# The last up block of the last regular expert job on partitions 0 to 63, in eight transfers, summed in two halves

## The edit

The up block with k = 7 of job 7 takes twice its room in the ring: partition p of the first 64 holds row p and, behind it, row p + 64. It is fetched by eight transfers, each of eight partitions four apart and both of their rows. A small transfer copies the tokens' values that belong to rows 64 to 127 to partitions 0 to 63 (`x_upper`). TensorE sums the block in two halves of 64 rows, with a matmul for each half and strip, so that it gives twice as many matmuls as before. The blocks behind it lie 3584 floats further on in the ring.

```diff
--- before.py
+++ after.py
@@ -68,6 +68,8 @@
 XW = [2048, 1536]
 ROWS = 4
 UP_TAIL = 3
+HALF = P // 2
+LANES = 8
 
 
 
@@ -137,6 +139,11 @@
     return 1024 * ROWS if step[0] == "d" else sum(XW)
 
 
+def narrow(j, o, jobs):
+
+    return isinstance(j, int) and (j, o) == (jobs - 1, 15)
+
+
 def plan_ring(job, jobs, straddle=True):
 
     pieces, freed_by, before, at = [], [], [], 0
@@ -144,7 +151,7 @@
         pieces.append([])
         freed_by.append([])
         for o, step in enumerate(job):
-            size = block_floats(step)
+            size = block_floats(step) * (2 if straddle and narrow(j, o, jobs) else 1)
             if not straddle and at + size > RING:
                 at = 0
             here = [(at, min(at + size, RING))] + ([(0, at + size - RING)] if at + size > RING else [])
@@ -347,6 +354,7 @@
         turned_rows = view(o_flat, 768, GROUPS_X, KD, GROUP)
         hidden0_t = view(memT[:, :, :].rearrange("p k n -> p (k n)"), 0, GROUPS_X, slab(0) // GROUP, GROUP)
         hidden1_t = view(rvg[:, :, :, :].rearrange("p a t n -> p (a t n)"), 0, GROUPS_X, slab(1) // GROUP, GROUP)
+        x_upper = view(memT[:, :, :].rearrange("p k n -> p (k n)"), 1536, GROUPS_X, GROUP)
         slot_of = sb("slot_of", [P, NT, 8])
         job_row = sb("job_row", [P, JOBS_MAX + 1])
         slot_now = sb("slot_now", [P, 2, NT, 2])
@@ -463,6 +471,7 @@
         ffn_hid = Signal(sem("ffn_hid"), units)
         ffn_tr = Signal(sem("ffn_tr"), units)
         x_scaled = sem("x_scaled")
+        upper_moved = sem("upper_moved")
         first_x_act = sem("first_x_act")
         first_x_dve = sem("first_x_dve")
         y_copied_act = sem("y_copied_act")
@@ -521,7 +530,7 @@
 
         def transfers(j, o):
 
-            return 0 if by_row(j, o) else len(PIECES[j][o])
+            return 0 if by_row(j, o) else len(PIECES[j][o]) * (P // (2 * LANES) if narrow(j, o, E) else 1)
 
         def expert_in(j, o):
 
@@ -702,6 +711,9 @@
                         sp.wait_ge(groups_full, needs[1])
                 else:
                     sp.wait_ge(expert_used, expert_done(*FREED_BY[j][o]))
+                if narrow(j, o, E):
+                    load_narrow(e, o, j)
+                    return
                 if by_row(j, o):
                     for n in range(ROWS):
                         to = ring_at(j, o, n * D)
@@ -711,6 +723,17 @@
                 for lo, hi in expert_pieces(j, o):
                     sp.dma_start(ring[:, lo:hi], expert_source(e, o)[:, at:at + hi - lo]).then_inc(expert_landed[o], 16)
                     at += hi - lo
+
+            def load_narrow(e, o, j):
+
+                (lo, hi), = expert_pieces(j, o)
+                at, col = JOB[o][1] * P, "gu".index(JOB[o][0]) * F
+                sp.wait_ge(x_scaled, j)
+                sp.dma_start(x_upper[0:HALF, :, :], x_t[HALF:P, :, JOB[o][1], :]).then_inc(upper_moved, 16)
+                for base, i in [(base, i) for base in (0, HALF // 2) for i in range(HALF // 2 // LANES)]:
+                    rows = slice(base + i, base + HALF // 2, HALF // 2 // LANES)
+                    source = moe_w_gu[0, bass.ds(e, 1), at:at + P, col:col + F].rearrange("a (h p) n -> p (a h) n", h=2)[rows, :, :]
+                    sp.dma_start(ring[rows, lo:hi].rearrange("p (h n) -> p h n", h=2), source).then_inc(expert_landed[o], 16)
 
             def opening_needs(o):
 
@@ -2712,6 +2735,15 @@
 
                 which, k = JOB[o]
                 dst = (gate_banks if which == "g" else up_banks)[g][v]
+                if narrow(j, o, E):
+                    at, cols = ring_at(j, o, 0), slice(0, slab(v))
+                    for h in range(2):
+                        w = ring[0:HALF, at + h * F + v * 4 * UNIT:at + h * F + v * 4 * UNIT + slab(v) * STRIPS].rearrange(
+                            "p (b q c) -> p q b c", q=STRIPS, c=GROUP * ROWS)
+                        rows = x_upper[0:HALF, g, :] if h else x_t[0:HALF, g, k, :]
+                        for q in range(STRIPS):
+                            ins = pe.matmul(dst[rows_of(q), cols], rows, w[:, q, :, :], start=False, stop=(h == 1))
+                    return ins
                 b, hi = 4 * v, 4 * v + slab(v) // P
                 while b < hi:
                     at = ring_at(j, o, b * UNIT)
@@ -2744,6 +2776,8 @@
                     for o in range(D0 - UP_TAIL, D0):
                         if v == 0:
                             pe.wait_ge(expert_landed[o], expert_in(j, o))
+                            if narrow(j, o, E):
+                                pe.wait_ge(upper_moved, 16)
                         for g in range(groups):
                             ins = up_products(j, o, g, v)
                         if v:
```

## The program it belongs to

```python
def swiglu(h, w_gu, w_down):
    g, u = jnp.split(h @ w_gu, 2, axis=-1)
    return (jax.nn.silu(g) * u) @ w_down

def moe_ffn(h, router_w, w_gu, w_down):
    logits = (h @ router_w).astype(jnp.float32)
    top_val, top_idx = lax.top_k(logits, TOP_K)
    top_w = jax.nn.softmax(top_val, axis=-1)
    gate = jnp.sum(jax.nn.one_hot(top_idx, N_EXPERTS, dtype=jnp.float32) * top_w[..., None], axis=-2)
    gate = gate.astype(h.dtype)
    out = jnp.zeros_like(h)
    for e in range(N_EXPERTS):
        out = out + gate[..., e:e + 1] * swiglu(h, w_gu[e], w_down[e])
    return out
```

## The kernel as it stood

| | |
|---|---|
| time, median of 3 runs | 1841.4 us (1840.83 to 1841.71) |
| the profiled execution's own time | 1841.84 us |
| its span in the profile | 1839.8 us |
| TensorE matmuls busy | 1789.2 us, 97% of the span |
| mean granted TensorE clock | 0.997 |
| VectorE busy, ScalarE busy | 804.1 us (44%), 578.3 us (31%) |
| read from HBM | 523.88 MB |
| transfer rate in most of the second half of the span | 425 to 426 GB/s |

### One profiled run, no edit

One profiled execution on the slowest core, in us unless ns is written; L12 is line 12 of the kernel. 1 busy time (PEld: TensorE's weight loads), 2 busy tenths in 40 slices (PEclk: granted clock), 3 DMA queues, 4 the chain that ended last, 5 costly groups with the idle time before them and its releaser, 6 DMA issues.

```text
span 1839.8 us, 29825 instructions
## 1 busy us (share of the span) xinstructions
PE 1789.2 (97%) x13056; PEld 1101.4 (60%) x13056; DVE 804.1 (44%) x1132; ACT 578.3 (31%) x786; POOL 61.9 (3%) x160
## 2 busy tenths in 40 slices
PE   8999999999999999999999999999999999799987
PEld 7888788888888888778888433333323333233322
DVE  6877777655555677776774311101011010101002
ACT  6666654554434445674453100000000000000001
POOL 5300000000000021000000000000000000000000
PEclk9999999999999999999999999999999999999999
DMA  8445565455555555456556999999999999999996
GB/s 296 154 159 160 160 183 183 146 175 186 188 197 190 167 180 164 138 161 189 178 187 243 426 394 414 428 425 425 426 426 426 426 426 425 426 425 426 426 426 277
DMA packets 128946, 526.87 MB, mean 286 GB/s; under 512 B 7656, under 2 KB 31792, under 8 KB 105392
## 3 DMA queue, kind: packets, MB, share of 16 engines
q1 hardware_dynamic: 128288, 524.66, 74.7%
q10 hardware_dynamic: 528, 0.29, 0.1%
HBM read 523.88 MB, written 1.05 MB: 285 GB/s over the span
## 4 chain that ended last, share of the span: by engine, by line
PE 87%; DMA 11%; DVE 1%; ACT 0%; issue 0%; SPq 0%; DVEq 0%; ACTq 0%
PE bank L2722 21%; PE bank L2259 14%; PE bank L2261 14%; PE bank L2260 14%; DMA ring<-in_moe_w_gu 9%; PE bank L2765 7%; PE bank L2651 3%; PE bank L2772 3%; DMA ring<-in_moe_w_down 2%; PE bank L2307 2%; PE bank L2649 2%; PE bank L2827 1%; PE bank L2325 1%; PE bank L2347 1%; PE bank L2813 1%; PE bank L2675 0%
## 5 line engine op out<-in xcount | busy, mean ns | idle before, releaser
L2722 PE MATMUL bank<-ring,o_buf 128*32 128x512 f32 (+2 forms) x5320 | 492.3, 528 | 23.8 <-DMA ring<-in_moe_w_gu 23.8
L2259 PE MATMUL bank<-w_hi,stat 128*128 128x512 f32 (+1 forms) x1168 | 458.0, 392 | 0.3 <-DVE low_in_place L2194 0.3
L2260 PE MATMUL bank<-low_in_place,stat 128*128 128x512 f32 (+1 forms) x1168 | 452.9, 388 | 0.0
L2261 PE MATMUL bank<-w_hi,stat 128*128 128x512 f32 (+1 forms) x1168 | 452.8, 388 | 0.0
L1400 DVE TENSOR_TENSOR low_in_place<-raw,w_hi 128x2048 fp32r<-128x2048 f32 (+1 forms) x161 | 367.4, 2283 | 132.1 <-ACT w_hi L926 131.7
L2722 PEld LDWEIGHTS bank<-ring,o_buf 128*32 128x32 f32 x5320 | 170.5, 110 | 346.5 <-issue 301.0
L926 ACT ACTIVATE w_hi<-raw 128x2048 fp32r<-128x2048 f32 (+1 forms) x161 | 305.8, 1904 | 216.8 <-DMA raw<-in_dense_w_gu 55.6
L2259 PEld LDWEIGHTS bank<-w_hi,stat 128*128 128x128 f32 x1168 | 219.6, 188 | 49.9 <-issue 6.0
L2261 PEld LDWEIGHTS bank<-w_hi,stat 128*128 128x128 f32 x1168 | 219.5, 188 | 45.2
L2260 PEld LDWEIGHTS bank<-low_in_place,stat 128*128 128x128 f32 x1168 | 219.7, 188 | 42.7
L1963 DVE TENSOR_TENSOR heads_t<-bank,heads_t 128x512 f32<-128x512 f32 (+1 forms) x32 | 18.4, 615 | 343.2 <-PE bank L2722 343.2
(11 more groups left out here) (346 smaller groups left out, 1294.3 us busy)
## 6 DMA issues: line engine op xcount, KB each, us to landing
ring<-in_moe_w_gu SPq DMA_DIRECT2D x118, 1792.0 KB, 31.6
ring<-in_moe_w_down SPq DMA_DIRECT2D x55, 2048.0 KB, 32.5
raw<-in_w_in SPq DMA_DIRECT2D x55, 1024.0 KB, 4.9
raw<-in_dense_w_gu SPq DMA_DIRECT2D x28, 1024.0 KB, 5.1
raw<-in_w_xkv SPq DMA_DIRECT2D x16, 1024.0 KB, 5.3
raw<-in_dense_w_down SPq DMA_DIRECT2D x14, 1024.0 KB, 5.0
raw<-in_w_branch SPq DMA_DIRECT2D x8, 1024.0 KB, 5.1
raw<-in_w_branch SPq DMA_DIRECT2D x16, 512.0 KB, 6.2
```

The lines of the kernel that those rows point to most:

```text
L2259: pe.matmul(dst, x_hi, wh, start=start, stop=False)
L2260: pe.matmul(dst, x_hi, wl, start=False, stop=False)
L2261: return pe.matmul(dst, x_lo, wh, start=False, stop=stop)
L2722: ins = pe.matmul(dst[rows_of(q), cols], x_t[:, g, k, :], w[:, q, :, :], start=(k == 0), stop=(k == KD - 1))
```

## Expected

Weight stream bounds the end up to the last up block, then TensorE nearly does. Terms -4.3, +1.9, +3.2, -1.4 give -0.6 us; with -1.1 for the wait, -1.7 us: 1839.8 us, within 1838.4 to 1844.6.

## On the chip

The edit cost 0.51% of the run time.

The changed kernel takes 1850.86 us (median of 6 runs, 1849.96 to 1852.39) against 1841.3 us before (median of 6 runs): a ratio of 1.0051 with an interval of 1.0041 to 1.0061, 9.5 us slower. The spans of the two profiled executions, 1849.3 and 1839.8 us, differ by the same 9.5 us.

What follows compares the result with a forecast made beforehand.

Steps and rivals of the forecast that it cites:

- Eight of sixteen engines run 10 us ahead: End of the kernel, 1816 to 1826 us: mean DMA share of one half read as eight engines some 10 us ahead.
- The new transfers go through the engines that are ahead, and the block lands before 1787.8: Last up block: fetched in 8.6 us by engines ahead, landing before the preceding block; its sum goes on 4.3 us sooner.
- The eight that are used might lag: the block at 1796.4 us, the time at 1847 us: Strongest other side, last up block: lagging engines land it at 1796.4, twice the products follow, 1847 us; no chance of its own.
- The low clock before the first down product goes, -1.4 us: Last up blocks, 1792 to 1796 us: clock of 0.65 goes with the second idle stretch; 64 matmuls take 6.1, not 7.49 us.
- A second set of products, +3.2 us: Sum of the last up block on TensorE: the split block costs a full block's products once more, +3.2 us.
- The wait of 1.14 us for the down blocks vanishes: TensorE's one wait between 1792.09 and 1828.63 us: gone as down blocks land 4.3 us sooner, -1.1 us.
- The copy of the token values and the later issues of the down blocks stay hidden: Around the last up block's fetch: the copy and later issues stay hidden behind the deep queue; no time added.

## Afterwards

### Why the prediction was wrong

The main cause of the 9.5 us: the eight small transfers always use DMA engines 0 to 7, and engines 5 and 6 of these are among the eight that run some 10 us late. They had twice the usual bytes of the block to carry and delivered it at 1796.2 us instead of 1792.1. TensorE had by then idled for 2.5 and 4.3 us, was granted half its clock for 17.1 us, and did twice the block's products in that time. When the same eight transfers were cut to engines 0 to 4 (the other rows left out, all products kept), the block was there at 1788.3 and the kernel took 1839.4 us; with as many bytes on all eight engines the block came at 1793.7 and the kernel took 1845.8 us, and the changed kernel 1850.9 us.

- **Eight of sixteen engines run 10 us ahead.** The prediction read this from a DMA share of one half over the last 10 us. Right: the landings of each share show eight engines 10 us ahead at the last up block.
- **The new transfers go through the engines that are ahead, and the block lands before 1787.8.** Here the prediction failed: the block landed at 1796.2. It took this as its likeliest case, with nothing in its rows to say which engines these were. Tiny transfers of 1 to 16 partitions showed that 0 to 4, 7, 8 and 15 are ahead and 5, 6 and 9 to 14 behind. Six of eight engines ahead are no help when a block is complete only with its last row.
- **The eight that are used might lag: the block at 1796.4 us, the time at 1847 us.** This was named as the strongest other side. Two lagging engines are enough for it, and the landing came as it said, at 1796.2. Its time was some 4 us too low (by its own terms, 4.3 us later, 3.2 us of products and 1.1 us of wait saved, it would be 1847.8 rather than 1847 us): it had no term for the clock. The sum grew by 7.1 us, not by 3.2.
- **The low clock before the first down product goes, -1.4 us.** Wrong in sign, as a consequence of the late block. The sum of the last up blocks took 14.4 us. With matmuls added that kept TensorE busy until the landing the granted clock stayed full, the sum took 9.0 us, and the kernel 1846.7 us. In the kernel before, the same remedy shortened the sum and gave nothing (1842.4 against 1841.9 us), as TensorE then waited for the down blocks; that part of the predicted gain counted only together with earlier landings.
- **A second set of products, +3.2 us.** Right at the full clock: the sum takes 9.0 us against about 6.0 us in the kernel before, both with TensorE kept busy. At the low clock the set cost more: without it the sum took 9.8 instead of 14.4 us and the kernel 1846.2 us.
- **The wait of 1.14 us for the down blocks vanishes.** It does, but not for the reason given. Engines 5 and 6 deliver the down blocks later than before (down block 1 at 1806.0 instead of 1801.8), and TensorE is so late itself that it meets none of them.
- **The copy of the token values and the later issues of the down blocks stay hidden.** Right. Each small transfer holds the issuing queue for 0.7 to 0.9 us, all eight about 7 us, and the run on engines 0 to 4 had all of this and was not slowed by it.

The parts, by the two profiles: 4.1 us later start of the last up block, 7.1 us longer sum (about 3.0 for the second set at the full clock, about 4.1 more for the clock: 5.4 us in the changed kernel less 1.3 in the one before), 1.7 us back from down products that run through: 9.5 us.

Why do eight engines lag at all? They are the ones that lose time when instructions are fetched. Between 1100 and 1720 us the kernel before fetched 48 packets of instructions, 16 KB and 1.07 us each, one about every 13 us, and in this time the later eight shares of a block fell from 0.6 to 9.0 us behind the earlier eight, by the means of their landings. Most of it is lost where a packet starts: from one block to the next the lagging eight together lose 1.16 us in a step with a packet and 0.13 us in one without. With most products of six jobs left out, 27 packets were fetched, the lag grew by 4.0 instead of 8.4 us (at the last job it was 5.3 instead of 9.8 us), and the time fell to 1838.2 us; the same cuts in the changed kernel brought its small transfers in 4.75 us sooner, and its time to 1846.4 us. The packets bear no engine's number, so that these eight engines carry them is read from the time that is lost and not from the packets' own rows. 48 packets of 1.07 us are 6.4 us for each of eight engines, against the 8.4 us by which the lag grew, and 27 packets are 3.6 against 4.0 us; what makes the rest is open.

### What to carry to other kernels

Here a transfer of few partitions used a fixed subset of the DMA engines, and an engine that lagged made it late: before moving work to engines that "are ahead", find out by name which ones are, with tiny transfers of 1 to 16 partitions. When a DMA share of one half at the end suggests idle engines, it tells how many and not which. And price a late landing with the clock that follows the wait: here the sum behind it took 14.4 us at the low clock and 9.0 us at the full one.

### What the runs showed of the hardware that was not expected

- **Two sets of engines, made by instruction fetches.** Under a weight stream of 425 GB/s for 800 us eight engines fell 10 us behind the other eight, 1.16 us of engine time at each fetched packet of instructions. Leaving out most TensorE products of six jobs, with the same weights fetched, took 3.5 us off the whole kernel.
- **A transfer of n partitions, up to 16, used the engines 0 to n-1.** The tiny transfers of 1 to 16 partitions showed nested sets of landings, and for n below 16 one increment right at the issue. The Trainium skill says both in DMA: Bandwidth & Descriptors, "Why a DMA increments its semaphore by 16 and not by 1": the lowest-numbered k engines are used and the issuing sequencer writes the other 16 - k at once. The trace agrees.
- **Sixteen engines that write to one half of the partitions halve the rate.** Two transfers of 64 partitions each to partitions 0 to 63 fell to 198 to 210 GB/s and the kernel took 1859.5 us; the same sizes to the even and then the odd partitions kept 423 to 430 GB/s and 1841.9 us. The eight-partition transfers of the changed kernel, to partitions 0 to 63, kept 416 to 436 GB/s; the same form to partitions 64 to 127 fell to 204 GB/s. The Trainium skill has this in SBUF — State Buffer, "Door 1: The DMA port swizzle": partitions 0 to 63 reach only 8 of the 16 ports. The trace agrees. So of the two ways tried to fetch the layout of the change, only the eight-partition transfers keep the rate, and these bind it to engines 0 to 7.
- **One kernel got the low clock in some executions and not in others.** With a part of the waits filled, three executions took 1849.9 to 1850.9 us at a mean granted clock of 0.993 to 0.995 and two 1845.9 and 1846.6 us at 0.996; with nearly all of them filled nine took 1845.8 to 1848.2 us at 0.996 to 0.999.
